# Sums of squares of the MLP output: seven chunks added on VectorE, two matmuls on TensorE instead of eight

**Trace summary.** The page is one execution under the profiler, slowest core; times in us unless marked ns, Lnnn a source line. Parts: engine busy times, 40 slices in busy tenths (PEclk is TensorE's granted clock), DMA queues, the critical chain, the costliest instruction groups (busy, mean ns, idle before and its releaser), DMA issues.

```text
span 2178.9 us, 30918 instructions; the slowest of 8 cores (2172.4 to 2178.9 us)
## 1 busy us (share of the span) xinstructions
PE 2046.6 (94%) x9833; PEld 950.2 (44%) x10032; DVE 1139.6 (52%) x1637; ACT 1042.2 (48%) x1783; POOL 273.8 (13%) x270
## 2 busy tenths in 40 slices
PE   1889999999989999999998999999999899999995
PEld 0444444444434444444444444444444344444442
DVE  4466765877468500651047776666756661045203
ACT  2678996222376511452137899722227552133211
POOL 4002131111000010001120112211100001100110
PEclk9999999999999999999999999999999899999998
DMA  9507025886624787687750422285751467769772
GB/s 160 146 1 59 1 21 94 111 115 97 155 39 83 112 77 78 116 181 77 72 97 40 40 21 20 59 110 76 96 155 20 94 110 74 73 112 197 78 78 77
DMA packets 274666, 186.40 MB, mean 86 GB/s; under 512 B 219856, under 2 KB 262992, under 8 KB 267984
## 3 DMA queue, kind: packets, MB, share of 16 engines
q0 software_dynamic: 265360, 123.91, 48.5%
q1 hardware_dynamic: 9152, 60.50, 8.1%
HBM read 283.12 MB, written 25.17 MB: 141 GB/s over the span
## 4 chain that ended last, share of the span: by engine, by line
PE 83%; DVE 5%; DMA 4%; ACT 3%; issue 3%; POOL 0%; DVEq 0%; ACTq 0%; SPq 0%; POOLq 0%
PE ps L682 20%; PE ps L671 19%; PE ps L636 15%; PE ps L612 5%; PE ps L546 5%; PE ps L651 5%; PE ps L597 5%; PE ps L536 3%; PE ps L660 3%; DMA ring<-w_in 2%; PE ps L512 2%; ACT H L811 1%; DMA ring<-w_ff 1%; DVE xr L1184 1%; DVE Y L1090 1%
## 5 line engine op out<-in xcount | busy, mean ns | idle before, releaser
L671 PE MATMUL ps<-H,ring 128*128 128x512 bf16 x2006 | 452.5, 385 | 24.7 <-ACT H L811 21.1
L682 PE MATMUL ps<-M,ring 128*128 128x512 bf16 x2007 | 449.3, 379 | 2.3
L863 ACT ACTIVATE X<-ps,bias_sb 128x512 bf16<-128x512 f32 (+3 forms) x640 | 366.2, 628 | 36.5 <-PE ps L597 16.0
L636 PE MATMUL ps<-H,ring 128*128 128x512 bf16 x1506 | 360.0, 379 | 2.1 <-ACT Y L953 0.5
L671 PEld LDWEIGHTS ps<-H,ring 128*128 128x128 bf16 x2048 | 202.4, 99 | 272.5 <-issue 37.8
L682 PEld LDWEIGHTS ps<-M,ring 128*128 128x128 bf16 x2048 | 200.4, 98 | 241.7
L953 ACT ACTIVATE Y<-ps 128x512 f32<-128x512 f32 x192 | 114.0, 597 | 312.2 <-PE ps L636 312.2
L1333 DVE TENSOR_TENSOR M<-bias_sb 128x512 bf16<-128x512 f32 x128 | 88.4, 691 | 320.7 <-ACT bias_sb L974 320.5
L818 ACT ACTIVATE Y<-ps 128x512 f32<-128x512 f32 x112 | 66.4, 593 | 378.9 <-PE ps L682 371.3
L612 PE MATMUL ps<-X,M 128*128 128x512 bf16 (+3 forms) x634 | 219.8, 347 | 14.3 <-ACT X L863 8.5
L636 PEld LDWEIGHTS ps<-H,ring 128*128 128x128 bf16 x1536 | 150.1, 98 | 181.7 <-issue 1.0
(11 more groups left out here) (130 smaller groups left out, 2166.1 us busy)
## 6 DMA issues: line engine op xcount, KB each, us to landing
ring<-w_ff POOLq DMA_DIRECT2D x64, 1024.0 KB, 10.9
X<-w_ada POOLq DMA_DIRECT2D x20, 1024.0 KB, 8.6
ring<-w_in POOLq DMA_DIRECT2D x64, 256.0 KB, 8.3
xmix<-M SPq DMA_DIRECT2D x4, 2048.0 KB, 11.0
xff<-X SPq DMA_DIRECT2D x4, 2048.0 KB, 6.8
X<-xmix SPq DMA_DIRECT2D x4, 2048.0 KB, 12.9
ring<-w_in POOLq DMA_DIRECT2D x6, 1024.0 KB, 22.4
X<-xT SPq DMA_DIRECT2D x4, 1024.0 KB, 12.2
```

What stands on the lines that cost most here:

```text
L636: mm = e.matmul(out[:], lhsT=k8(s)[:, k, b * 128:(b + 1) * 128], rhs=H[:, t, k, :], start=k == 0, stop=k == KD - 1)
L671: mm = e.matmul(out[:], lhsT=k8(s)[:, k, cc * 128:(cc + 1) * 128], rhs=H[:, hf * 2 + tl, k, :], start=k == 0, stop=k == KD - 1)
L682: mm = e.matmul(out[:], lhsT=k32(s)[:, kc, :], rhs=aT(kc, tl), start=kc == 0, stop=kc == 31)
L863: e.activation(out=PT[:, n % 8, off:TT], in_=ps[n % 3][:, off:TT], func=AF.Exp, bias=bias_sb[:, g, h, j:j + 1], scale=0.125).then_inc(bank ...
```

**Old kernel.**

| what | value |
|---|---|
| time, median of 3 runs | 2183.5 us (2183.03 to 2184.18) |
| the profiled execution's own time | 2180.42 us |
| its span on the slowest core | 2178.9 us (all cores 2172.4 to 2178.9) |
| TensorE matmul (PE) busy | 2046.6 us, 94% |
| VectorE (DVE) busy | 1139.6 us, 52% |
| ScalarE (ACT) busy | 1042.2 us, 48% |
| chain that ended last | PE 83%, DVE 5%, DMA 4%, ACT 3% |
| granted TensorE clock, mean | 0.987 to 0.988 of full speed |

**Reference program.**

```python
def rmsnorm(x, g):
    xf = x.astype(jnp.float32)
    y = xf * lax.rsqrt(jnp.mean(xf * xf, axis=-1, keepdims=True) + RMS_EPS)
    return (y * g.astype(jnp.float32)).astype(x.dtype)

def hybrid_layer(x, c, ...):
    ...                                   # token mixer, gives y
    x = x + gate_m[:, None] * rmsnorm(y, g_mix_post)
    h2 = rmsnorm(x, g_ff_pre) * (1.0 + scale_f[:, None]) + shift_f[:, None]
    y2 = jnp.square(jax.nn.relu(h2 @ w_ff1)) @ w_ff2
    return x + gate_f[:, None] * rmsnorm(y2, g_ff_post)
```

**Patch.** It concerns the MLP output's statistics alone (`f4`). ScalarE still squares each chunk, now into f32 for k = 0 to 6 (k = 0 straight into the accumulator `xr`) and into bf16 for k = 7. VectorE adds the squares of k = 1 to 6 to the accumulator; its sixth addition writes the total as bf16. TensorE multiplies ones by that total and by the bf16 square of k = 7. The two matmuls stand in TensorE's order where those of k = 6 and k = 7 stood. The buffers reuse those of `relus`, `xr` and `sqx`, with waits for their former readers.

```diff
@@ y_chunk_before
-            return "f4", hf * 2 + tl, k
+            return ("f4", hf * 2 + tl, {KD - 2: 0, KD - 1: KD - 1}[k]) if k >= KD - 2 else None
@@ build_nc
+        sqf = (relus[0], relus[1])
+        sum_bf, last_sq = sqx[:, 0:2, :], sqx[:, 2:4, :]
...
+        def square_slot(l, t, k):
+            added = [at for at in ff2_order(l, t // 2) if 0 < at[0] < KD - 1]
+            return added.index((k, t % 2)) % 2
@@ tensor_program, y_stats
+                if what == "f4" and k == 0:
+                    e.wait_ge(sum_ready.sem, sum_ready[l, t, KD - 2])
+                    e.matmul(ps[b][:], lhsT=ones_bf[:], rhs=sum_bf[:, t % 2, :], start=True, stop=False)
+                    return
+                if what == "f4":
+                    e.wait_ge(sqf_ready.sem, sqf_ready[l, t, k])
+                    e.matmul(ps[b][:], lhsT=ones_bf[:], rhs=last_sq[:, t % 2, :], start=False, stop=True).then_inc(
+                        banks.full[b], 1)
+                    return
@@ scalar_program, square_x, at k == 0
+                    if what == "p1" and nl > 0 and t % 2 == 0:
+                        e.wait_ge(*banks.filled(("st", nl - 1, "f4", t + 1)))
@@ scalar_program, square_y
+                if what == "f4":
+                    square_to_sum(l, t, k)
+                    return
...
+            summed = []
+            def square_to_sum(l, t, k):
+                if k == 0:
+                    e.wait_ge(h_ready.sem, h_ready[l, "f1", 3, KD - 1] if t < 2 or l == DEPTH - 1 else
+                              h_ready[l + 1, "p1", 1, KD - 1])
+                    dst = xr[:, t % 2, :]
+                elif k == KD - 1:
+                    e.wait_ge(*banks.filled(("st", l, "f1", 3) if t < 2 or l == DEPTH - 1 else ("st", l + 1, "p1", 1)))
+                    dst = last_sq[:, t % 2, :]
+                else:
+                    dst = sqf[square_slot(l, t, k)]
+                    if len(summed) >= 2:
+                        e.wait_ge(sum_ready.sem, sum_ready[summed[-2]])
+                    summed.append((l, t, k))
+                e.wait_ge(*banks.released(("y2", l, t // 2, k, t % 2)))
+                e.activation(out=dst, in_=y_of("f4", t)[:, k, :], func=AF.Square).then_inc(
+                    sqf_ready.sem, sqf_ready.mark((l, t, k)))
@@ vector_program
+            def sum_squares(l, t, k):
+                if k == 0 or k == KD - 1:
+                    return
+                acc = xr[:, t % 2, :]
+                e.wait_ge(sqf_ready.sem, sqf_ready[l, t, k])
+                if k > 1:
+                    e.wait_ge(sum_ready.sem, sum_ready[l, t, k - 1])
+                if k == KD - 2:
+                    e.wait_ge(*banks.filled(("st", l, "f1", 3) if t < 2 or l == DEPTH - 1 else ("st", l + 1, "p1", 1)))
+                slot = square_slot(l, t, k)
+                e.tensor_tensor(out=sum_bf[:, t % 2, :] if k == KD - 2 else acc, in0=acc, in1=sqf[slot], op=ALU.add).then_inc(
+                    sum_ready.sem, sum_ready.mark((l, t, k)))
@@ vector_program, stretch, in a unit of the second matmul stage, ahead of that unit's residual and multiply
+                        else:
+                            c, tl = ff2_order(l, hf)[u - U_F2[hf]]
+                            sum_squares(l, hf * 2 + tl, c)
```

More of the change, by code:

```diff
@@ L399, in build_nc @@
         sqx_ready = Sig(sem("sqx_ready"))
+        sqf_ready = Sig(sem("sqf_ready"))
         rstd_ready = Sig(sem("rstd_ready"))
@@ L422, in build_nc @@
         a_ready = Sig(sem("a_ready"))
+        sum_ready = Sig(sem("sum_ready"))
         vones_ready = Sig(sem("vones_ready"))
@@ L431, in build_nc @@
         sigs = x_in + [s for pair in x_start for s in pair] + x_out + vec_in + wpool_in + ring_in + mod_in + last_start_in + [
-            cons_in, c_in, ident_in, mneg_in, wf_in, sc_ready, sqy_ready, sqx_ready, rstd_ready, h_ready,
+            cons_in, c_in, ident_in, mneg_in, wf_in, sc_ready, sqy_ready, sqx_ready, sqf_ready, sum_ready, rstd_ready, h_ready,
             softplus_ready, sums_ready, att_ready, relu_ready, const_ready, mod_ready, column_ready, xr_ready, h0_ready, yr_ready, x_ready, bias_ready,
```

**Outcome.** New time over old: 0.9954, so close to no change.

The changed kernel took 2174.5 us (median of 8 runs). It stands to the kernel before as 0.9954, with a 95% interval of 0.9941 to 0.9968: 10.0 us faster, between 7.0 and 12.9 us. The ratio leaves out executions that took 66 us or more above the fastest of their kernel (four of eight before, and two of eight after, in which a die shows a lower granted clock), so the plain medians of all eight, 2216.7 and 2174.5 us, cannot be set against each other. The profiled execution took 2174.56 us, with a span of 2172.9 us on the slowest core.

A forecast was written before the change was run, and what follows sets the result against it. The prediction took TensorE to set the pace in the second MLP stage; 47 removed statistics matmuls at 0.22 us save 10.3 us, additions hidden: 2183.5 - 10.3 = 2173.2 us, range 2170.5 to 2177.5 us.

The forecast's parts named there:

- TensorE sets the pace in the second MLP stage, and each statistics matmul there holds up the next group: Second MLP stage: back-to-back groups of 32 matmuls, 6.91 us each; a statistics matmul between two delays the next by 0.22 us.
- the base of the sum, 2183.5 us: Whole program: the time of the kernel before, from which the forecast subtracted 10.3 us.
- 47 matmuls at 0.22 us = 10.3 us: TensorE, second MLP stages: of 48 removed statistics matmuls 47 lie on the path, saving 0.22 us each, 10.3 us in all.
- one of the 48 wins nothing: Last tile, chunk 5: its removed matmul stands behind the last group whose copy starts the closing chain, so off the path.
- 48 additions on VectorE cost nothing: VectorE, second MLP stage, almost idle: each added addition takes about 0.70 us and has a group's 6.91 us of room.
- ScalarE's square costs the same with an f32 result: ScalarE, MLP output statistics: squares cost the same in f32; a square takes 0.63 us.
- The total is asked for one group later, so nobody waits: TensorE's matmul on the total comes one whole group later; copy, square and addition take 2 us, so its operand should be ready.
- The prediction's way to slower: TensorE waits out 2 us at each of eight tiles' totals and eight last chunks: about 2205 us; chance of slower 0.03.
- The closing chain is neither longer nor shorter: Program end: VectorE's last addition runs beside ScalarE's 0.68 + 0.64 us for 1/rms, before the residuals; nothing added or won.

**Why the prediction was right, and where it was off.**

**TensorE sets the pace in the second MLP stage, and each statistics matmul there holds up the next group.** Right, and this is the main cause of the whole outcome: of 64 such matmuls 48 went, and each of the four stages became 2.6 us shorter (113.3 to 110.7 us), 10.2 to 10.4 us in all. With six matmuls per tile put back that wait for nothing, and all else as in the changed kernel, the stages were 113.3 us again and the time was 2184.4 us, 1.000 of the kernel before. So it was the time on TensorE, and not the semaphore waits that left with the matmuls.

**Where it was off: the base of the sum, 2183.5 us.** The prediction took it from three runs of the kernel before and put nothing for how far such a median moves with the same kernel. This is the one step of the forecast time that did not hold: over eight runs the median of the kernel before was 2216.7 us, so the plain medians stand 42.2 us apart, four times the 10.3 us foreseen. Nothing shows that the other 32 us come from the change. The stages account for 10.2 to 10.4 us, the ratio for 10.0, and in a later set of 17 runs the kernel before had a median of 2183.6 us again. Why the median of the eight lay so high stays open. No cost, wait or overlap that the prediction names on the path was shown wrong.

**47 matmuls at 0.22 us = 10.3 us.** Measured 10.0 us by the ratio 0.9954, with an interval of 7.0 to 12.9 us; the forecast was 2173.2 us and the median 2174.5 us. The price of one is nearer to 0.216 us (32 of them in 6.91 us), which makes 10.2 us for 47. That one of the 48 wins nothing fits the traces: on the same core the time from the start of the last matmul to the end grew by 0.2 us (22.8 to 23.0). The Trainium skill, "TensorE: Matmul & The Clock Gate", section "Wait — 56ns, not 53.3ns?", states 215.7 ns from start to start for 512 columns at the upper level of the clock; the trace agrees (6.91/32 = 0.216 us).

**48 additions on VectorE cost nothing.** Right. Such an addition took 0.69 us in the trace after, and VectorE's busy time grew by 32.6 us, from 1139.6 to 1172.2, beside a TensorE that did not wait. Without any of them the kernel stood at 0.9961 (0.9947 to 0.9974), not faster than with them (0.9954), with second stages of the same 110.7 us. The Trainium skill, "VectorE: DVE Perf Modes", section "The TRN2 errata — SBUF-src ops pay a fixed extra latency per instruction", gives 691 ns for an f32 addition of 512 elements per partition; the trace agrees (0.69 us).

**ScalarE's square costs the same with an f32 result.** Right: 0.63 us into f32 as into bf16, and ScalarE's busy time is 1042.5 us after 1042.2.

**The total is asked for one group later, so nobody waits.** Right, and this carries the result. In the last second stage copy, square and addition were done 4.4 us before TensorE came, and in the whole program it never waited for a total. With the two matmuls moved up by one group, TensorE waited 20.0 us for totals and 12.5 us for the last chunks, and the kernel took 2212 us, 1.013 of the time before. The prediction's way to slower, waits at each total and each last chunk, thus exists in an order of work that this kernel does not have. Its price was 7 us short (2205 us foreseen). Its 32 us of waits were nearly those measured, 32.5, by some luck: a total cost 2.5 us and a last chunk 1.56, not 2 each. What it lacked is the granted clock, whose four falls cost another 6.3 us.

**The closing chain is neither longer nor shorter.** Right: the last addition ran from 2145.05 to 2145.74 us, beside ScalarE's 1/rms, which was ready before 2146.35, when the residuals began. From the last-but-one group's copy to the first residual it was 2.86 us before and 2.85 us after.

What was left out of the prediction is how little one pair of traces shows of a difference like this: their spans are 6.0 us apart where the stages give over 10, chiefly since the slowest core of the second one reached the first MLP matmul 5.3 us later (652.1 against 646.8 us), by a start that the change does not touch. The stages' lengths and the timed ratio are what shows the 10 us.

**What to carry to other kernels.**

Where TensorE runs without a gap, a sum over partitions made of several matmuls by ones can be shortened by adding the operands elementwise on an idle engine first; each matmul saved is worth its full start-to-start time, and in this kernel the additions were free, 0.69 us each in a group's 6.91 us. Place the matmul on the total a group later than its last operand: that latency (a wait of 2.5 us at each total and of 1.6 us at each last chunk here, and the falls of the clock behind some of them) is what turned the same change from 0.5% faster into 1.3% slower. Judge a gain of half a per cent by the length of the stages it touches and by timed ratios, since the way to the first MLP matmul alone varied by 4 to 6 us among the cores of one execution.

**What the runs showed of the hardware that was not expected.**

With the two matmuls moved up by one group, TensorE waited 2.49 us at a time in a stream that was otherwise without gaps, and behind four of eight such waits on one core the granted clock fell to its lower level for a while: it was 0.86 on average over the 25 us with two of them, and the groups took 8.75 and 8.47 us in place of 7.07. A short wait on TensorE could so cost 1.5 to 1.7 us beyond its own length. This had been named as possible before the run, without a price.
